# Moving a four-tap convolution of the queries from GpSimd to VectorE, one operation behind each block of own-token products

## The chip, the cores and the metric

The kernel runs as one program on the 8 cores of a Trainium2 chip. Every core computes the output rows of its own 64 tokens; the cores exchange nothing. A core has TensorE (PE, with its weight loads as PEld), VectorE (DVE), ScalarE (ACT), GpSimd (POOL) and SyncE (SP), which issues the DMA transfers. Each engine works through its own list of instructions in order, and the lists are tied together by semaphores. The metric is the device time of the slowest core in microseconds (us).

## The reference, cut to what matters

One layer of a hybrid encoder over 16 meta tokens and 512 frames of width 1024, all in float32. A layer norm is followed by one wide projection, whose columns feed two token mixers: sliding-window attention with sinks, and a gated delta rule in 8 heads of 128. Their outputs are gated, added and projected, and a SwiGLU feed-forward part follows, with layer norms between. The lines that the change touches are those which make the queries of the delta rule:

```python
qkv = jax.nn.silu(_causal_depthwise_conv(qkv, conv_w)).astype(jnp.float32)   # CONV_K = 4 taps per channel
qf, kf, vf = jnp.split(qkv, [G_QK, 2 * G_QK], axis=-1)
qf = _l2norm(qf.reshape(b, lp, G_HEADS, G_DK)) * (G_DK ** -0.5)
...
def step(s, xs):                                   # over chunks of tokens
    q_i, k_i, u_i, w_i, a_i, gl = xs
    v_new = u_i - jnp.einsum('bhcd,bhde->bhce', w_i, s)
    o = jnp.einsum('bhcd,bhde->bhce', q_i, s) + jnp.einsum('bhij,bhje->bhie', a_i, v_new)
    s = s * gl[..., None, None] + jnp.einsum('bhcd,bhce->bhde', k_i, v_new)
```

Only a core's own 64 tokens need queries, so the convolution of the queries works on a tile of 128 partitions by 8 heads by 64 tokens: four multiplications by a tap and three additions, seven operations over 128x512 elements. A silu follows.

## The kernel before, in words

**Stages.** The kernel first turns the layer-normed input into columns and projects keys and values for all tokens (line 802, PE at full width; DVE convolves them, lines 1474 and 1476). Then come the delta rule's chunks: one of 16 tokens and four of 128, of which the last holds the core's own tokens. They are called chunk 0 to chunk 4 here. Each runs in two groups g of four heads, through stages named by a letter: k (keys turned, ACT scales them into `ktok` and squares them, DVE sums the squares in `kss`, POOL takes a power, `knorm`), v (ACT scales `vtok`), d (decay factors: DVE writes `X` in line 1511, ACT takes the exponential into `dec` in line 1216, DVE scales `dec` in line 1543), g (key products, DVE lines 1525 to 1534), y and z in levels (the inverse of a triangular matrix, built by doubling: PE multiplies in line 983 or 1016, DVE works on the result in lines 1552, 1560 and 1624 to 1632, and PE goes on with that), s, p and t (new values and the new state, DVE lines 1571 to 1576, 1601 and 1604). In chunk 4 there are also q, w, r, o and f for the own tokens.

**Order.** `plan()` writes one list of steps. Every engine walks this list and does its own part of each step, so the position of a step in the list is its position in each engine's order. Between the delta stages `plan()` lays side work for the own tokens (`own_steps`): the columns of the queries (line 829, finished by DVE in `q_cols`), then blocks of 512 KB of weights (`grp`, line 859, four matmuls each), five groups of eight blocks: aq, gz, mgb, mga, wa. Behind a block there may stand a step of cost 0: a fold, an attention step, or a step of the queries. A step of cost 0 follows its block directly.

**The queries.** `q_cols` is multiplied by the taps on POOL (lines 1801 to 1804), in four steps, the first with one operation and the others with two. The last tells the semaphore `q_conv`. In the step `qtanh` ACT waits for it and takes the tanh of `q_own` into `q_tmp` (line 1329). In `qsilu` DVE waits for that and forms the silu with two operations (lines 1648 and 1649), and tells `q_ready`, which the stage q of chunk 4 and one load of SP wait for. These six steps stand behind the first six blocks of the group aq.

**The helper `step`** of an engine ends an operation with a semaphore and waits for it, so the next operation of the same engine starts when the first is written.

**Afterwards.** The stage f of chunk 4 gives the delta rule's output. SP waits for it before it issues the transfers of the bias and norm rows (`rows_sb`, line 778). The branch products, the output projection, a norm and the feed-forward part follow, with weights that come by DMA in blocks of 512 KB.

Of the kernel before, what the change touches and what calls it, by code (L numbers as in the profile page):

```python
# [9 lines left out]
ALU = mybir.AluOpType  # L10
# [3 lines left out]
P = 128  # L14
D = 1024
KT = D // P
# [3 lines left out]
OWN = SEQ // NCORES  # L20
# [10 lines left out]
GH, DK = 8, 128  # L31
CONV_K = 4
# [28 lines left out]
B_GROUPS = B_GQ + GH  # L61
# [37 lines left out]
COL_QCONV = COL_CONV + NKV * CONV_K  # L99
# [77 lines left out]
def own_steps():  # L177

    side = []
    for b in range(B_AKV, B_GROUPS):  # L180
        side += [(4 * (WKEYS if b < B_GQ else P), ("col", b, k)) for k in range(KT)] + [(0, ("colend", b))]
    att = [("values",)] + [("att", a, s) for a in range(NUNITS) for s in range(ATT_STEPS)]
    queries = [("qconv", i) for i in range(CONV_K)] + [("qtanh",), ("qsilu",)]
    first, last = GROUP_AT["gz", 0], GROUP_AT["wa", 0]
    free = (last - first) * KT - 1
    behind_att = [1 + m * (free - 1) // (len(att) - 1) for m in range(len(att))]
    for n in range(last + 1):
        for k in range(KT):
            side.append((BLOCK_COST, ("grp", n, k)))
            if k + 1 == FOLD_LAG and n:  # L190
                side.append((0, ("fold", n - 1)))
            if n < first and queries:
                side.append((0, queries.pop(0)))
            elif (n - first) * KT + k in behind_att:
                side.append((0, att.pop(0)))
        side.append((0, ("grpend", n)))
    assert not att and not queries
    return side
# [153 lines left out]
def build(nc, xseq, meta, wstream, consts, cols, rows, short, out):  # L352
    with ExitStack() as ctx:
# [25 lines left out]
        col = keep("col", [P, NCOLS])  # L379
# [181 lines left out]
        q_conv = sem("q_conv")  # L561
# [31 lines left out]
        def wait_taken(eng, *key):  # L593
            bank, before = use[key]
            eng.wait_ge(taken[bank], before + 1)
# [752 lines left out]
        def _(dve):  # L1348
# [289 lines left out]
            def col_tile(b):  # L1638
# [3 lines left out]
                dst = col_target(b)  # L1642
                take(nc.vector.tensor_tensor(dst, dst, ps[:, use["col", b][0], n + out_:2 * n], ALU.add), "col", b)

            def finish_queries():

                dve.wait_ge(q_tanh, 1)
                step(nc.vector.tensor_scalar(q_tmp[:], q_tmp[:], 0.5, 0.5, ALU.mult, ALU.add))
                nc.vector.tensor_tensor(q_own[:], q_own[:], q_tmp[:], ALU.mult).then_inc(q_ready, 1)
# [80 lines left out]
            for what, *at in steps:  # L1730
                if what == "kv":
                    convolve(at[0])
                elif what == "logits":
                    decay_logits()
                elif what == "decays":
                    wait_taken(dve, "decays")
                    step(nc.vector.tensor_scalar(neg_eg[:], eg[:, :, 0, :], -1.0, None, ALU.mult))
                elif what == "delta":
                    delta(*at)
                elif what == "colend":  # L1740
                    col_tile(at[0])
                elif what == "fold":
                    fold_result(at[0])
                elif what == "qsilu":
                    finish_queries()
                elif what == "att":
                    attention(*at)
                elif what == "grp" and at == [GROUP_AT["out", 0], 0]:
                    dve.wait_ge(rows_landed, 2 * 16 * (NROWS - R_BOUT))
                    dve.wait_ge(hs_landed, 2 * 16)  # L1750
                    step(nc.vector.scalar_tensor_tensor(out=hs[:], in0=hs[:], scalar=ALPHA, in1=rows_sb[:, 0, :],
                                                        op0=ALU.mult, op1=ALU.add))
                elif what == "grpend":
                    group_end(at[0])
                elif what == "mix":
                    mixed_variance(*at)
                elif what == "norm1":
                    late_norm(LN1)
                elif what == "norm2":
                    late_norm(LN2)  # L1760
                done = block_done(what, at)
                if done is not None:
                    split_lo(done + RING)

        @block.gpsimd
        def _(pool):
            count = [0]

            def step(ins):

                count[0] += 1
                ins.then_inc(pool_step, 1)
                pool.wait_ge(pool_step, count[0])

            def power(dst, src, exponent, semaphore, wait, value):
                pool.wait_ge(wait, value)
                nc.gpsimd.tensor_tensor(dst, src, exponent, ALU.pow).then_inc(semaphore, 1)  # L1777

            def norm_power(i):
                c = norm_tile(i)[2]  # L1780
                power(rstd[:c, i:i + 1], var_eps[:c, i:i + 1], minus_half[:c, 0:1], rstd_ready, var_ready, i + 1)

            def delta(stage_, n, g):
                c = rows_of(stage_, n)
                kind = stage_[0]
                if kind == "k":
                    power(knorm[:c, g], kss[:c, g], half[:c, 0:4], knorm_ready[g], kss_ready[g], n + 1)
                elif kind == "q":
                    power(rq[:, g], qss[:, g], minus_half[:, 0:4], rq_ready[g], qss_ready[g], 1)
                elif kind == "o":  # L1790
                    power(onorm[:, g], oss[:, g], minus_half[:, 0:4], onorm_ready[g], oss_ready[g], 1)

            def convolve_queries(i):

                at = COL_QCONV + GH * i
                taps = col[:, at:at + GH].unsqueeze(2).to_broadcast([P, GH, OWN])
                src = q_cols[:, :, i + 1:i + 1 + OWN]
                if i == 0:
                    for b in (B_GROUPS - 2, B_GROUPS - 1):
                        wait_taken(pool, "col", b)  # L1800
                    step(nc.gpsimd.tensor_tensor(q_own[:], src, taps, ALU.mult))
                    return
                step(nc.gpsimd.tensor_tensor(q_tmp[:], src, taps, ALU.mult))
                ins = nc.gpsimd.tensor_tensor(q_own[:], q_own[:], q_tmp[:], ALU.add)
                if i < CONV_K - 1:
                    step(ins)
                else:
                    ins.then_inc(q_conv, 1)

            pool.wait_ge(powers_ready, 1)  # L1810
            for i in range(NIN):
                norm_power(i)
            for what, *at in steps:
                if what == "delta":
                    delta(*at)
                elif what == "mix":
                    norm_power(*at)
                elif what == "qconv":
                    convolve_queries(at[0])


def constant_matrices():
# [96 lines left out]
```

## Time and profile before

| | |
|---|---|
| time before, median of 2 runs | 478.2 us (474.86 and 481.53) |
| profiled execution | 471.41 us |
| its span on the slowest core (core 0) | 469.6 us |
| spans of the eight cores | 459.4 to 469.6 us |
| PE busy | 422.7 us, 90% of the span, 3891 matmuls |
| DVE busy | 269.4 us, 57%, 559 instructions |
| ACT busy | 141.3 us, 30%, 297 |
| POOL busy | 27.1 us, 6%, 32 |
| moved by DMA | 84.74 MB, 180 GB/s in the mean |

The profile is of one execution, on its slowest core. Times are microseconds from the start of the span. A matmul's row shows its operands as tile names (`ps` is the accumulator memory). In a row of the timeline the first number is the start, the second the busy time of the rows merged into it, and the bracket at the end the idle time of that engine before it, with what ended it; without a bracket there was none worth naming. "issue" stands for time in which the engine waited for nothing that the profile shows. The chain of waits is followed back from the last instruction of the window, at each step to what released it. The granted clock of TensorE is given as a share of full speed: 1.00 is 2.4 GHz, 0.50 is 1.2 GHz, and values between are stretches with both.

### The profile page before, as it was taken

To read this page: it belongs to the slowest core of one execution; us is meant where nothing else is said; L and a number is where in the kernel's file an instruction comes from. 1 tells how busy PE (TensorE), PEld (TensorE's weight loads), DVE (VectorE), ACT (ScalarE), POOL (GpSimd) and SP (SyncE) were. 2 spreads that over 40 slices of the span, in tenths; PEclk is the share of its full clock that TensorE was granted. 3 is DMA by queue.
4 is the path that set the end of the run, shared out by engine and by line. 5 is a ranking of instruction groups with operands and counts; after the bars stand their busy time and mean duration, and the time that the engine had idled before them with its cause. 6 is when DMAs were issued, how large, how long until landed. Compare 5 with 4: busy or idle time off the path is not lost.

```text
span 469.6 us, 9446 instructions; the slowest of 8 cores (459.4 to 469.6 us)
## 1 busy us (share of the span) xinstructions
PE 422.7 (90%) x3891; PEld 319.5 (68%) x3891; DVE 269.4 (57%) x559; ACT 141.3 (30%) x297; POOL 27.1 (6%) x32
## 2 busy tenths in 40 slices
PE   7988999999999995999889988999999929999993
PEld 3888999988998785888666456765766517333561
DVE  4877656678567676667656676679658413000002
ACT  3656845383325651024002520353120000211100
POOL 0000000010000100001510100030000100000000
PEclk9999979999999798899899999999999978999997
DMA  7874312221123231123799852265628999999950
GB/s 195 254 266 104 100 46 91 91 88 47 51 87 113 75 112 61 47 88 140 246 305 359 304 202 100 68 259 198 252 91 279 313 283 346 324 331 342 315 221 22
DMA packets 24475, 84.74 MB, mean 180 GB/s; under 512 B 2849, under 2 KB 3489, under 8 KB 24433
## 3 DMA queue, kind: packets, MB, share of 16 engines
q1 hardware_dynamic: 24434, 84.15, 55.0%
q8 instruction: 31, 0.51, 0.4%
q14 instruction: 10, 0.08, 0.1%
HBM read 83.61 MB, written 0.26 MB: 179 GB/s over the span
## 4 chain that ended last, share of the span: by engine, by line
PE 52%; issue 18%; DVE 17%; ACT 5%; DMA 4%; SPq 1%; POOL 1%; POOLq 0%; DVEq 0%; ACTq 0%
PE ps L802 20%; PE ps L983 11%; PE ps L859 6%; PE ps L1016 6%; DMA rows_sb<-in_rows 2%; PE ps L829 2%; DMA xin<-in_xseq 1%; DVE Y L1532 1%; ACT vtok L1208 1%; DVE U L1525 1%; SPq L778 1%; PE ps L996 1%; PE ps L925 1%; DVE cacc L1476 1%; PE ps L896 1%
## 5 line engine op out<-in xcount | busy, mean ns | idle before, releaser
L802 PE MATMUL ps<-hT,whi 128*128 128x264 f32 x544 | 104.9, 293 | 3.3 <-DVE low_wst L1442 1.7
L802 PEld LDWEIGHTS ps<-hT,whi 128*128 128x128 f32 x544 | 85.5, 192 | 4.8 <-issue 2.2
L802 PE MATMUL ps<-hT,low_wst 128*128 128x264 f32 x272 | 78.1, 287 | 0.0
L802 PEld LDWEIGHTS ps<-hT,low_wst 128*128 128x128 f32 x272 | 52.1, 192 | 0.0
L1476 DVE SCALAR_TENSOR_TENSOR cacc<-cbuf,col,cacc 128x528 f32<-128x528 f32 x48 | 36.9, 769 | 1.7
L1442 DVE TENSOR_TENSOR low_wst<-wst,whi 128x1024 fp32r<-128x1024 f32 x29 | 35.2, 1221 | 3.4 <-ACT whi L1137 3.2
L983 PEld LDWEIGHTS ps<-X,U 64*64 64x64 f32 (+1 forms) x672 | 22.6, 134 | 16.6 <-issue 15.2
L983 PE MATMUL ps<-X,U 64*64 64x64 f32 (+1 forms) x672 | 26.3, 221 | 7.6 <-DVE X L1534 7.1
L829 PE MATMUL ps<-hT,whi 128*128 128x256 f32 (+1 forms) x96 | 30.6, 343 | 0.9 <-ACT cbuf L1171 0.9
L1137 ACT ACTIVATE whi<-wst 128x1024 fp32r<-128x1024 f32 x29 | 30.2, 1051 | 0.0
L1671 DVE TENSOR_TENSOR hid<-sgate,ps 128x256 f32<-128x256 f32 (+1 forms) x6 | 2.4, 399 | 42.8 <-ACT sgate L1256 42.8
L1171 ACT ACTIVATE cbuf<-ps,col 128x528 f32<-128x528 f32 x16 | 11.2, 698 | 51.2 <-PE ps L802 51.2
L829 PE MATMUL ps<-hT,low_wst 128*128 128x256 f32 (+1 forms) x96 | 26.3, 298 | 0.0
L983 PE MATMUL ps<-Y 64*64 64x64 f32 x512 | 21.4, 237 | 4.2 <-issue 3.7
L1777 POOL TENSOR_TENSOR knorm<-kss,half 128x4 f32<-128x4 f32 (+1 forms) x10 | 10.1, 1010 | 251.9 <-DVE kss L1514 251.9
L983 PEld LDWEIGHTS ps<-Y 64*64 64x64 f32 x512 | 19.3, 149 | 6.0 <-issue 5.7
L1552 DVE TENSOR_TENSOR Y<-ps,cst 128x128 f32<-128x128 f32 (+2 forms) x46 | 12.8, 279 | 17.4 <-PE ps L983 14.1
L829 PEld LDWEIGHTS ps<-hT,whi 128*128 128x128 f32 x96 | 19.5, 203 | 2.8 <-issue 2.0
L1474 DVE TENSOR_SCALAR cacc<-cbuf,col 128x528 f32<-128x528 f32 x16 | 7.9, 495 | 21.4 <-ACT cbuf L1171 15.0
L829 PEld LDWEIGHTS ps<-hT,low_wst 128*128 128x128 f32 x96 | 19.5, 203 | 0.7 <-issue 0.7
L1240 ACT ACTIVATE stage<-ps 128x512 f32<-128x512 f32 (+1 forms) x13 | 7.1, 547 | 42.7 <-PE ps L859 42.6
L1560 DVE TENSOR_TENSOR X<-X,ps 128x128 f32<-128x128 f32 (+1 forms) x44 | 12.4, 281 | 13.1 <-PE ps L983 11.9
(277 smaller groups left out, 705.6 us busy)
## 6 DMA issues: line engine op xcount, KB each, us to landing
wst<-in_wstream SPq DMA_DIRECT2D x68, 512.0 KB, 5.5
more_h<-in_wstream SPq DMA_DIRECT2D x25, 512.0 KB, 10.3
more_kv<-in_wstream SPq DMA_DIRECT2D x22, 512.0 KB, 9.4
more_whi<-in_wstream SPq DMA_DIRECT2D x18, 512.0 KB, 16.8
more_work<-in_wstream SPq DMA_DIRECT2D x8, 512.0 KB, 14.5
more_att<-in_wstream SPq DMA_DIRECT2D x6, 512.0 KB, 12.9
more_ktok<-in_wstream SPq DMA_DIRECT2D x4, 512.0 KB, 12.9
xin<-in_xseq SPq DMA_DIRECT2D x3, 512.0 KB, 10.5
```

Source lines behind the costliest of these rows:

```text
L802: mm = nc.tensor.matmul(dst, w, v[:, k, at:at + n], start=start and m == 0, stop=stop and m == 2)
L829: mm = nc.tensor.matmul(dst, w, hT[:, :, k, at:at + n], start=(k == 0 and m == 0), stop=(k == KT - 1 and m == 1))
L859: mm = nc.tensor.matmul(ps[OWN * h:OWN * (h + 1), bank, 0:wide], acts[:, per * k + t, :], w[:, (2 * t + h) * wide:(2 * t + h + 1) * wide], ...
L983: mm = nc.tensor.matmul(dst, lhs, rhs, start=True, stop=True)
L1016: mm = nc.tensor.matmul(dst, lhs, rhs, start=True, stop=True)
L1137: nc.scalar.activation(whi[:, b % RING, :], raw_block(b), ACT.Copy).then_inc(w_hi, 1)
L1171: nc.scalar.activation(dst, ps[:, bank:bank + 2, 0:HALF], ACT.Identity, bias=col[:, COL_KV + j:COL_KV + j + 1]).then_inc(taken[bank], 1)
L1442: nc.vector.tensor_tensor(low_block(b), raw_block(b), whi[:, b % RING, :].bitcast(F32), ALU.subtract).then_inc(w_lo, 1)
L1476: ins = nc.vector.scalar_tensor_tensor(out=acc, in0=src, scalar=tap, in1=acc, op0=ALU.mult, op1=ALU.add)
L1552: take(tt(blocks(heads(Y, g, c, w)), src, blocks(pairs), ALU.mult), *key)
L1560: take(tt(old, old, new, ALU.subtract), *key)
L1777: nc.gpsimd.tensor_tensor(dst, src, exponent, ALU.pow).then_inc(semaphore, 1)
```

## The change

The seven operations of the convolution go from POOL's list to DVE's, with the same operands. Each is a step of its own now, so there are seven `qconv` steps in place of four, and `qtanh` and `qsilu` follow behind them. They stand one behind each block, as before: the first eight behind the eight blocks of aq, and `qsilu` behind the first block of gz. Nothing on PE and on SP changes its place. The wait of POOL for the last two column tiles is gone (DVE writes those tiles itself, earlier in its own order); a wait of DVE on its own operation stands behind each of the seven.

```diff
-    queries = [("qconv", i) for i in range(CONV_K)] + [("qtanh",), ("qsilu",)]
+    queries = [("qconv", i) for i in range(2 * CONV_K - 1)] + [("qtanh",), ("qsilu",)]
...
-            if n < first and queries:
+            if queries:
                 side.append((0, queries.pop(0)))
-            elif (n - first) * KT + k in behind_att:
+            if (n - first) * KT + k in behind_att:
                 side.append((0, att.pop(0)))
...
+            def convolve_queries(m):
+
+                tap = (m + 1) // 2
+                at = COL_QCONV + GH * tap
+                taps = col[:, at:at + GH].unsqueeze(2).to_broadcast([P, GH, OWN])
+                src = q_cols[:, :, tap + 1:tap + 1 + OWN]
+                if m == 0:
+                    step(nc.vector.tensor_tensor(q_own[:], src, taps, ALU.mult))
+                elif m % 2:
+                    step(nc.vector.tensor_tensor(q_tmp[:], src, taps, ALU.mult))
+                else:
+                    ins = nc.vector.tensor_tensor(q_own[:], q_own[:], q_tmp[:], ALU.add)
+                    if tap < CONV_K - 1:
+                        step(ins)
+                    else:
+                        tell(ins, q_conv, 1)
...
+                elif what == "qconv":
+                    convolve_queries(at[0])
...
-                for b in (B_GROUPS - 2, B_GROUPS - 1):
-                    wait_taken(pool, "col", b)
-                    step(nc.gpsimd.tensor_tensor(q_own[:], src, taps, ALU.mult))
...
-                step(nc.gpsimd.tensor_tensor(q_tmp[:], src, taps, ALU.mult))
-                ins = nc.gpsimd.tensor_tensor(q_own[:], q_own[:], q_tmp[:], ALU.add)
...
-                elif what == "qconv":
-                    convolve_queries(at[0])
```

**First place: DVE at the last levels of the inverse in chunk 2.** `X` and `XT` are the inverse as it grows, `Y` is the product that PE multiplies next. Before:

```order
L1628 STREAM_TRANSPOSE XT<-X 64x4x64
L1552 TENSOR_TENSOR Y<-ps,cst 128x4x32 x2
L1560 TENSOR_TENSOR X<-X,ps 128x4x32
L1632 STREAM_TRANSPOSE XT<-X 32x4x32 x2
L1560 TENSOR_TENSOR X<-X,ps 128x4x32
L1632 STREAM_TRANSPOSE XT<-X 32x4x32 x2
L1567 TENSOR_SCALAR XT<-ps 64x4x64 x2
L1571 TENSOR_TENSOR Y<-ps,neg_eg 128x512
L1573 TENSOR_TENSOR vtok<-vtok,Y 128x512
L1571 TENSOR_TENSOR Y<-ps,neg_eg 128x512
```

And now:

```order
L1628 STREAM_TRANSPOSE XT<-X 64x4x64
L1656 TENSOR_TENSOR q_own<-q_own,q_tmp 128x512
L1552 TENSOR_TENSOR Y<-ps,cst 128x4x32 x2
L1560 TENSOR_TENSOR X<-X,ps 128x4x32
L1632 STREAM_TRANSPOSE XT<-X 32x4x32 x2
L1560 TENSOR_TENSOR X<-X,ps 128x4x32
L1632 STREAM_TRANSPOSE XT<-X 32x4x32 x2
L1654 TENSOR_TENSOR q_tmp<-q_cols,col 128x512
L1567 TENSOR_SCALAR XT<-ps 64x4x64 x2
L1571 TENSOR_TENSOR Y<-ps,neg_eg 128x512
L1573 TENSOR_TENSOR vtok<-vtok,Y 128x512
L1656 TENSOR_TENSOR q_own<-q_own,q_tmp 128x512
```

Operations 3, 4 and 5 of the seven have come in here. Operations 1 and 2 stand in the same way ahead of the pairs of line 1552 at two earlier levels. Operation 6 stands between the two operations of line 1576, where the two of the silu stood before.

**Second place: DVE at the change from chunk 2 to chunk 3.** `dec` and `state` are the decay factors and the state of the delta rule, `aqT` the folded group aq. Before:

```order
L1517 TENSOR_TENSOR rho<-rk_64,beta 128x4
L1543 TENSOR_TENSOR dec<-dec,rho 128x512 x2
L1601 TENSOR_TENSOR state<-state,eg 128x512
L1604 TENSOR_TENSOR state<-state,ps 128x512
L1601 TENSOR_TENSOR state<-state,eg 128x512
L1604 TENSOR_TENSOR state<-state,ps 128x512
L1657 TENSOR_TENSOR aqT<-ps,col 128x512
```

And now (line 1674 is the line 1657 of before):

```order
L1517 TENSOR_TENSOR rho<-rk_64,beta 128x4
L1656 TENSOR_TENSOR q_own<-q_own,q_tmp 128x512
L1543 TENSOR_TENSOR dec<-dec,rho 128x512 x2
L1601 TENSOR_TENSOR state<-state,eg 128x512
L1604 TENSOR_TENSOR state<-state,ps 128x512
L1665 TENSOR_SCALAR q_tmp<-q_tmp 128x512
L1666 TENSOR_TENSOR q_own<-q_own,q_tmp 128x512
L1601 TENSOR_TENSOR state<-state,eg 128x512
L1604 TENSOR_TENSOR state<-state,ps 128x512
L1674 TENSOR_TENSOR aqT<-ps,col 128x512
```

Operation 7 stands ahead of the two of line 1543 now, and the two operations of the silu between the two groups of the state.

**Third place: ACT, from the last level of the inverse in chunk 2 to the decay factors of chunk 3.** `stage` is the sum of the group aq on its way to the fold.

```order
 L1221 ACTIVATE Y<-ps 64x4x64 x2
-L1329 ACTIVATE q_tmp<-q_own 128x512
 L1201 ACTIVATE ktok_122<-ps,eg 128x128 x4
 L1203 ACTIVATE Y<-ps 128x512
...
 L1208 ACTIVATE vtok<-ps,knorm 128x128 x8
 L1216 ACTIVATE dec<-ps 128x512
+L1329 ACTIVATE q_tmp<-q_own 128x512
 L1240 ACTIVATE stage<-ps 128x512
 L1216 ACTIVATE dec<-ps 128x512
```

The tanh of the queries has moved from behind the inverse of chunk 2 to between the two groups of decay factors of chunk 3.

## Rows read from the trace of the kernel before

**Rows 1.** The page, part 4: shares of the chain of waits by engine.

```profile
PE 52%; issue 18%; DVE 17%; ACT 5%; DMA 4%; SPq 1%; POOL 1%; POOLq 0%; DVEq 0%; ACTq 0%
```

**Rows 2.** Spans and granted clock of the two longest cores.

```profile
core 0: 469.6 us, clock 0.953
...
core 3: 469.3 us, clock 0.957
```

**Rows 3.** Timeline of POOL, core 0: first and last operation of the convolution.

```profile
227.79 1.05 POOL L1801 TENSOR_TENSOR q_own<-q_cols,col 128x512 f32<-128x512 f32 x1 [12.21 <-DVE q_cols L1643]
...
234.99 1.27 POOL L1804 TENSOR_TENSOR q_own<-q_own,q_tmp 128x512 f32<-128x512 f32 x1
```

**Rows 4.** Timeline of DVE, core 0, where the operations go in and come out.

```profile
232.44 0.29 DVE L1552 TENSOR_TENSOR Y<-ps,cst 128x128 f32<-128x128 f32 x1 [1.45 <-PE ps L983]
...
238.67 0.29 DVE L1552 TENSOR_TENSOR Y<-ps,cst 128x128 f32<-128x128 f32 x1 [0.70 <-PE ps L983]
...
242.39 0.62 DVE L1552 TENSOR_TENSOR Y<-ps,cst 128x128 f32<-128x128 f32 x2
...
250.10 0.89 DVE L1567 TENSOR_SCALAR XT<-ps 64x256 f32<-64x256 f32 x2 [2.48 <-PE ps L1016]
...
253.94 0.69 DVE L1571 TENSOR_TENSOR Y<-ps,neg_eg 128x512 f32<-128x512 f32 x1 [0.68 <-PE ps L1016]
...
256.11 0.43 DVE L1648 TENSOR_SCALAR q_tmp<-q_tmp 128x512 f32<-128x512 f32 x1
256.57 0.69 DVE L1649 TENSOR_TENSOR q_own<-q_own,q_tmp 128x512 f32<-128x512 f32 x1
...
259.02 0.69 DVE L1513 TENSOR_REDUCE kss<-Y 128x4 f32<-128x512 f32 x1 [0.43 <-ACT Y L1203]
...
264.89 0.69 DVE L1543 TENSOR_TENSOR dec<-dec,rho 128x512 f32<-128x512 f32 x1 [2.51 <-ACT dec L1216]
```

**Rows 5.** Timeline of PE: core 0, then cores 1, 4 and 6.

```profile
227.53 0.88 PE L983 MATMUL ps<-X,U 64*64 64x64 f32 x16 [2.15 <-DVE X L1534]
...
231.64 1.15 PE L983 MATMUL ps<-X,U 64*64 64x64 f32 x32
...
244.94 1.24 PE L983 MATMUL ps<-Y,XT 64*64 64x64 f32 x17 [1.51 <-issue]
...
276.72 0.68 PE L983 MATMUL ps<-X,U 64*64 64x64 f32 x16 [1.46 <-DVE X L1534]
...
221.81 0.68 PE L983 MATMUL ps<-X,U 64*64 64x64 f32 x16 [2.15 <-DVE X L1534]
...
224.61 1.15 PE L983 MATMUL ps<-X,U 64*64 64x64 f32 x32
...
239.94 1.32 PE L983 MATMUL ps<-Y,XT 64*64 64x64 f32 x32 [0.28 <-issue]
...
227.80 0.86 PE L983 MATMUL ps<-X,U 64*64 64x64 f32 x16 [2.15 <-DVE X L1534]
```

**Rows 6.** Instructions of line 1216 on ACT: its table loads (duration in ns, first and last start).

```profile
L1216 ACT ACT_TABLE_LOAD  x2: 1283/1283/1283, 101.0 to 166.4; - x2
```

**Rows 7.** Chain of waits, core 0, at the change from chunk 2 to chunk 3.

```profile
265.28 0.50 ACT dec L1216
...
265.87 0.70 DVE dec L1543
...
266.60 0.70 DVE state L1601
...
269.49 0.70 DVE aqT L1657
...
276.12 0.46 DVE X L1534
```

**Rows 8.** Busy time by stretch, core 0: PE, PEld, DVE, ACT, POOL, granted clock, DMA share, GB/s.

```profile
229.00:232.00 3.00, 3.00 (x37) 1.58 (x35) 1.47 (x4) 0.00 (x0) 2.84 (x3) 0.62 1.01 322
```

**Rows 9.** Chain of waits, core 0, behind the end of the delta rule.

```profile
375.02 10.72 DMA rows_sb<-in_rows
```

## What the change should do to the time

> **What bounds the kernel now.** The page's part 4 comes first: PE holds 52% of the chain of waits, DVE 17%, POOL 1% [rows 1]. So POOL is no bound, and what is taken from it pays only where somebody waits for it. POOL's convolution runs from 227.79 to 236.26 us [rows 3], and nothing in the chain waits for it: its 1% stands for the powers of the norms. Taking these seven operations off POOL is worth nothing by itself, and the question is what they cost on DVE.
>
> In the chunks of the delta rule PE and DVE work alternately: DVE makes an operand, PE multiplies, DVE waits for the product. The timeline of DVE [rows 4] shows where DVE waits for PE, with the wait in brackets, and where it doesn't. The chain of waits at the change from chunk 2 to chunk 3 [rows 7] shows the other kind of place: from the second operation on `dec` at 265.87 us to the transpose that ends at 276.58 us DVE works without a pause, and PE waits 1.46 us for that transpose [rows 5]. There each further operation on DVE, or anything that lets it start later, moves the end. Core 0 and core 3 are the longest, 469.6 and 469.3 us [rows 2]; the kernel's time hangs on them.
>
> **The change, part by part.** The price of one convolution operation on DVE: an operation of 128x512 elements in float32 on two tiles took 0.69 us (line 1649 [rows 4]), and with the wait behind it the next starts 0.72 us after it (on `dec`, 265.87 to 266.60 in the chain [rows 7]). Bounds: 0.43 us, the operation with one tile and two constants [rows 4], and 1.27 us, POOL's own time for an addition [rows 3]. I take 0.72, since line 1649 has the same form.
>
> - Operation 1 goes ahead of the pair at 232.44 us, where DVE waits 1.45 us: hidden. Operation 4 (2.48 us of waiting at 250.10) and operation 7 (2.51 us at 264.89) too [rows 4]. If that cover were gone, each would cost its 0.72.
> - Operations 2 and 5 meet waits of 0.70 and 0.68 us (238.67 and 253.94 [rows 4]): 0.72 less that leaves 0.02 and 0.04, with some latency 0.05 each. The first is swallowed by the stall of the next point, so I count 0.05 for the two.
> - Operation 3 goes ahead of the pair at 242.39 us, where DVE has no wait [rows 4]. So PE gets this operand 0.72 us later. But PE then stops in the middle of the next level: after 15 of 32 matmuls it stands 1.51 us, with nothing that the profile shows as the cause [rows 5]. Four other cores stop behind the same matmul for 0.69 to 1.51 us and core 3 for 1.24; cores 4 and 5, with waits of 0.28 and 0.47 us, do not [rows 5]. The stop has a fixed place in PE's list and falls where the DMA engines are busy to 1.00 and more of their time [rows 8], so I read it as PE's instructions arriving late. If their transfer was asked for well before, it ends when it did, and operation 3 costs nothing on the two longest cores. If not, it costs 0.72. I take 0. The Trainium skill (Runtime: NRT & Kernel Launch, section Instruction fetch mechanics) has each engine's instructions refilled in blocks while it executes the block before, with the cost of a block's border mostly hidden. By that there would be no stop to hide behind, and the sum would be 2.45 us in place of 1.73; the trace speaks for the stop.
> - Operation 6 stands in place of the silu's two operations, between the two of line 1576. The silu took 0.46 + 0.72 = 1.18 us there [rows 4], so this stretch gets 0.46 us shorter. Nothing comes of it: DVE next waits for ACT's square (0.43 us at 259.02 [rows 4]), which hangs on PE. A gain of at most 0.43 is the other bound.
> - The tanh moves on ACT from a place where ACT had waited for the next product anyway to a place between the two exponentials of the decay factors. There ACT is the chain: 0.50 us from each operation of 128x512 to the next [rows 7], and DVE starts the second operation on `dec` when ACT is through (265.87). So +0.50 us. Bounds: 0, if ACT kept up, and 0.50 + 2 x 1.28 if tanh and exponential took turns in ACT's table. Line 1216 loads its table at 101.0 and 166.4 us only [rows 6], and the tanh stood between its uses, so no load is due.
> - The silu's two operations move between the two groups of the state, into DVE's stretch without a pause [rows 7]: +1.18 us, and PE's next transposed operand is that much later. Bounds: 0.43 + 0.43 and 2 x 0.72.
> - Nothing moves on PE or SP, so no transfer is moved past another. POOL's removed wait for the column tiles held nothing up: behind it in POOL's list stands `knorm`, 24 us later.
>
> Sum: 0.05 + 0 + 0.50 + 1.18 = **1.73 us** on the longest cores; what is behind it follows later by as much. From chunk 3 on PE and DVE go on taking turns, and the end of the delta rule starts SP's transfers of the rows, of which the last, issued at 375.02 us, takes 10.72 us to land and lets the output projection go on [rows 9]. The profiled execution would go from 471.4 to 473.1 us. That execution stands 1.4% under the median of the runs shown, 478.2 us. Against the median the forecast is 478.2 + 1.7 = **479.9 us**, 0.4% slower.
>
> **The rivals.**
>
> *TensorE's clock falls at the new wait (slower).* In chunk 3 PE would wait longer ahead of the second group's first product: 1.46 + 1.73 = 3.2 us in all, about 1.0 of it for `aqT` (through at 270.19 us [rows 7], with some 0.7 us of other work of PE between) and 2.2 for the transpose. At the same step of chunk 2 PE waits 2.15 us on every core. Behind that wait the first 16 matmuls took 0.88 us on core 0 and 0.86 on core 6, and 0.68 on the other six [rows 5]: the granted clock on core 0 was 0.62 between 229 and 232 us [rows 8], so largely at the level of 1.2 GHz. From that step to the next level core 0 took 231.64 - 227.53 = 4.11 us and core 1 224.61 - 221.81 = 2.80: a price of 1.31 us. Behind waits of 1.46 us no core shows it. For it speaks that the new wait is as long as those that did it on two of eight cores; against it, that six kept the clock. The time: 478.2 + 1.7 + 1.3 = 481.2 us.
>
> *The operations on DVE are not covered (slower).* The place is the inverse of chunk 2. It decides there if PE waits for DVE at each level, so that the waits in rows 4 are only the way of one operand and not slack. Then each of the seven costs 0.72 us: 5.0 us more, 478.2 + 6.7 = 484.9 us. Against it: the cover at operations 1, 4 and 7 is two to three times an operation.
>
> *The loss is swallowed (not slower).* The place is the transfer of the rows [rows 9]: if the DMA engines, busy all the time there, deliver the rows when the blocks queued ahead are through, whenever SP issues them, and those blocks are not later, the projection starts as before. It decides if the queue ahead is longer than the 1.7 us. With the 0.43 us at operation 6 it may come out between 477.8 and 478.2 us. Against it: the blocks ahead go out as PE frees their slots, and PE is late by the same 1.7 us.
>
> *It doesn't do what it says.* The order shows all seven on DVE and none on POOL; I give this nothing.
>
> **How the numbers follow.** The forecast gets 0.50, the clock 0.22, the swallowed loss 0.15, the uncovered operations 0.08, and 0.05 is left for what I don't see. The forecast's own range is 478.7 to 480.9: at one end no cost of the tanh, 0.86 for the silu and the 0.43 of operation 6 gained; at the other operation 3 bare and 1.44 for the silu. The range goes from the swallowed loss to the clock, 477.8 to 481.2 us, and both ends move with the executions: the two runs shown lie 3.3 us either side of their median, and the profiled one 6.8 below. I take 473 to 485.5 us, which leaves the rest out. A measurement of this kernel can tell about 2%, 9.6 us, from no change. No case reaches that. What the spread of the executions may feign gives 0.03 for faster by over 2% and 0.04 for slower; 0.93 for within.
>
> **What would show it.** In the profile after: POOL without the three lines; seven operations of 0.69 us on DVE; waits of DVE of about 0.7 us less at operations 1, 4 and 7 and none at 2 and 5; PE's stop after 15 matmuls shorter by 0.7 us (if it keeps its length, operation 3 is bare); the second operation on `dec` 0.5 us later behind the first; DVE without a pause from there, longer by 1.18 us; PE's wait ahead of the second group's first product in chunk 3 near 2.2 us, and the granted clock behind it. The prediction falls if the stretch between `dec` and that transpose grows by less than a microsecond, if ACT loads a table at the tanh, or if the rows land no later in relation to the end of chunk 2.

## The result and the profile after

The changed kernel takes 475.41 us (median of 43 runs), the kernel before 472.97 us in the same series (42 runs). The ratio is 1.0059 with a 95% interval of 1.0037 to 1.0082, so 1.75 to 3.9 us slower. In this longer series before's median lies 5 us under the 478.2 of the two runs that the forecast started from, and so the 475.41 lies under the forecast's 479.9, inside its range. The ratio, and what follows, leave out executions and cores that were disturbed (longer, at a lower granted clock from the start, whatever the kernel); only in e4 and e11 such cores are counted in chunk 3, where they agree with the others.

The shares of the chain of waits, part 4 of the page after, hardly moved against [rows 1]:

```profile
PE 51%; issue 18%; DVE 18%; ACT 5%; DMA 3%; SPq 2%; POOL 1%; POOLq 0%; DVEq 0%; ACTq 0%
```

Nor does a pair of single executions show the loss: the longest core of the profiled execution is shorter than core 0 of before [rows 2]. Spans and granted clock of the changed kernel's cores 0 and 6:

```profile
core 0: 466.3 us, clock 0.968
...
core 6: 466.5 us, clock 0.967
```

The reason lies in chunk 2, where TensorE's stops make one core differ from another by more than the change: from chunk 2's first k-power to chunk 3's, the eight cores took 45.5 to 52.1 us before and 45.6 to 49.8 after (means 47.97 and 47.69). So the study goes by the next stretch, from chunk 3's first power to chunk 4's, which hardly varies: 47.4 us on six cores before and 47.8 on cores 0 and 3. It is read from the starts of `knorm` on POOL. Timeline of POOL (start, duration, engine, line, operation, in brackets the wait ahead), core 4 of before, then cores 4 and 0 of after:

```profile
254.03 1.01 POOL L1777 TENSOR_TENSOR knorm<-kss,half 128x4 f32<-128x4 f32 x1 [24.21 <-DVE kss L1514]
...
301.41 1.01 POOL L1777 TENSOR_TENSOR knorm<-kss,half 128x4 f32<-128x4 f32 x1 [44.31 <-DVE kss L1514]
```

```profile
256.75 1.01 POOL L1796 TENSOR_TENSOR knorm<-kss,half 128x4 f32<-128x4 f32 x1 [44.93 <-DVE kss L1514]
...
305.72 1.01 POOL L1796 TENSOR_TENSOR knorm<-kss,half 128x4 f32<-128x4 f32 x1 [45.91 <-DVE kss L1514]
...
255.79 1.01 POOL L1796 TENSOR_TENSOR knorm<-kss,half 128x4 f32<-128x4 f32 x1 [42.79 <-DVE kss L1514]
...
306.29 1.01 POOL L1796 TENSOR_TENSOR knorm<-kss,half 128x4 f32<-128x4 f32 x1 [47.43 <-DVE kss L1514]
```

Core 4 went from 47.38 to 48.97 us, core 0 to 50.50. After the change two cores (4 and 6) stand at 48.97 and 48.98, the other six at 50.09 to 50.52. So there are two parts: **1.58 us on every core, and 1.1 to 1.6 us more on six of eight.** The stretches of the delta rule ahead of it and behind it differ by no more than they scatter. (The 1.58 us counts from the 47.4 us of six cores; cores 0 and 3 began 0.4 us higher.)

**The first part** is on DVE and ACT. Timeline of DVE, core 0, answering [rows 4]: convolution operations 1, 2, 3 and 7, the two operations on `dec`, and the stretch behind them:

```profile
227.89 0.69 DVE L1652 TENSOR_TENSOR q_own<-q_cols,col 128x512 f32<-128x512 f32 x1
...
234.93 0.69 DVE L1654 TENSOR_TENSOR q_tmp<-q_cols,col 128x512 f32<-128x512 f32 x1
...
239.48 0.69 DVE L1656 TENSOR_TENSOR q_own<-q_own,q_tmp 128x512 f32<-128x512 f32 x1
240.21 0.62 DVE L1552 TENSOR_TENSOR Y<-ps,cst 128x128 f32<-128x128 f32 x2
...
258.21 0.69 DVE L1656 TENSOR_TENSOR q_own<-q_own,q_tmp 128x512 f32<-128x512 f32 x1
260.68 0.69 DVE L1543 TENSOR_TENSOR dec<-dec,rho 128x512 f32<-128x512 f32 x1 [1.77 <-ACT dec L1216]
262.17 0.69 DVE L1543 TENSOR_TENSOR dec<-dec,rho 128x512 f32<-128x512 f32 x1 [0.80 <-ACT dec L1216]
262.89 0.69 DVE L1601 TENSOR_TENSOR state<-state,eg 128x512 f32<-128x512 f32 x1
263.62 0.69 DVE L1604 TENSOR_TENSOR state<-state,ps 128x512 f32<-128x512 f32 x1
264.34 0.43 DVE L1665 TENSOR_SCALAR q_tmp<-q_tmp 128x512 f32<-128x512 f32 x1
264.80 0.69 DVE L1666 TENSOR_TENSOR q_own<-q_own,q_tmp 128x512 f32<-128x512 f32 x1
265.41 0.68 DVE L1601 TENSOR_TENSOR state<-state,eg 128x512 f32<-128x512 f32 x1
```

The convolution lies in DVE's waits: operation 7 shortened the wait ahead of the first `dec` from 2.51 [rows 4] to 1.77 us. Two things lie bare. The second operation on `dec` starts 1.49 us behind the first, where it was 0.98 ([rows 4, 7]: 264.89 and 265.87), 0.51 more; and the silu's two operations hold DVE from 264.34 to 265.41, 1.07 us. Together that is 1.58. The cause of the first stands in the timeline of ACT, core 0: the tanh (line 1329) between the exponentials of the two groups, 0.52 us from its start to the next operation.

```profile
259.96 0.61 ACT L1216 ACTIVATE dec<-ps 128x512 f32<-128x512 f32 x1
260.44 0.65 ACT L1329 ACTIVATE q_tmp<-q_own 128x512 f32<-128x512 f32 x1
260.96 0.62 ACT L1240 ACTIVATE stage<-ps 128x512 f32<-128x512 f32 x1
261.44 0.63 ACT L1216 ACTIVATE dec<-ps 128x512 f32<-128x512 f32 x1
```

**The second part** is TensorE's clock. Timeline of PE, core 0, then core 4, answering the 1.46 us at 276.72 in [rows 5]: the wait for `aqT`, the wait for the transposed operand, and the work behind it:

```profile
267.64 0.73 PE L1037 MATMUL ps<-akT,aqT 64*128 64x144 f32 x4 [0.85 <-issue]
...
274.07 0.68 PE L983 MATMUL ps<-X,U 64*64 64x64 f32 x16 [2.14 <-DVE X L1534]
274.61 1.46 PE L983 MATMUL ps<-Y 64*64 64x64 f32 x32
276.00 1.98 PE L859 MATMUL ps<-more_h,own 128*64 128x512 f32 x4
```

```profile
275.04 0.68 PE L983 MATMUL ps<-X,U 64*64 64x64 f32 x16 [2.14 <-DVE X L1534]
275.58 1.32 PE L983 MATMUL ps<-Y 64*64 64x64 f32 x32
276.84 1.08 PE L859 MATMUL ps<-more_h,own 128*64 128x512 f32 x4
```

Both cores wait 2.14 us. On core 4 the next four matmuls of 128x512 take 1.08 us, on core 0 1.98. The windows (busy time of PE, PEld, DVE, ACT, POOL, then granted clock, DMA share, GB/s) of core 0, then of core 4:

```profile
276.00:279.00 3.00, 3.00 (x12) 0.89 (x10) 0.90 (x3) 0.00 (x0) 0.00 (x0) 0.50 0.07 11
```

```profile
275.00:278.00 3.00, 2.96 (x53) 2.03 (x54) 2.21 (x8) 0.72 (x2) 0.00 (x0) 1.00 0.48 190
```

The clock stood at its lower level, 1.2 GHz, on core 0 and at 2.4 GHz on core 4.

### The profile page after: what moved, and what is told of

It is laid out like the page before. It is cut to its first block, busy times and chain, and to the rows that moved or that the text cites. A ratio compares the mean times of both kernels' runs of the same rounds, so it can differ in the third digit from the quotient of the medians.

```text
span 466.5 us, 9446 instructions; the slowest of 8 cores (463.4 to 466.5 us)
## 1 busy us (share of the span) xinstructions
PE 418.3 (90%) x3891; PEld 316.2 (68%) x3891; DVE 274.2 (59%) x566; ACT 141.2 (30%) x297; POOL 19.0 (4%) x25
## 4 chain that ended last, share of the span: by engine, by line
PE 51%; issue 18%; DVE 18%; ACT 5%; DMA 3%; SPq 2%; POOL 1%; POOLq 0%; DVEq 0%; ACTq 0%
PE ps L802 20%; PE ps L983 11%; PE ps L859 6%; PE ps L1016 6%; DMA rows_sb<-in_rows 2%; PE ps L829 2%; DMA xin<-in_xseq 2%; DVE Y L1532 1%; ACT vtok L1208 1%; DVE U L1525 1%; SPq L778 1%; PE ps L925 1%; DVE cacc L1476 1%; PE ps L996 1%; PE ps L896 1%
## 5 line engine op out<-in xcount | busy, mean ns | idle before, releaser
L802 PEld LDWEIGHTS ps<-hT,low_wst 128*128 128x128 f32 x272 | 52.0, 191 | 0.0
L983 PEld LDWEIGHTS ps<-X,U 64*64 64x64 f32 (+1 forms) x672 | 23.9, 141 | 17.6 <-issue 16.2
L983 PE MATMUL ps<-X,U 64*64 64x64 f32 (+1 forms) x672 | 27.6, 229 | 8.3 <-DVE X L1534 7.8
L829 PE MATMUL ps<-hT,whi 128*128 128x256 f32 (+1 forms) x96 | 29.3, 330 | 0.9 <-ACT cbuf L1171 0.9
L829 PEld LDWEIGHTS ps<-hT,low_wst 128*128 128x128 f32 x96 | 18.6, 194 | 0.7 <-issue 0.7
```

What stands on the lines that cost most here:

```text
L802: mm = nc.tensor.matmul(dst, w, v[:, k, at:at + n], start=start and m == 0, stop=stop and m == 2)
L829: mm = nc.tensor.matmul(dst, w, hT[:, :, k, at:at + n], start=(k == 0 and m == 0), stop=(k == KT - 1 and m == 1))
L983: mm = nc.tensor.matmul(dst, lhs, rhs, start=True, stop=True)
```

## The experiments

Theory A: the convolution on DVE is hidden; the late tanh and silu cost 1.58 us in chunk 3's chain, and the longer wait that they make brings TensorE's clock down on most cores. Rivals: the convolution's own place costs the time; the further 1.1 to 1.6 us is not the clock; an earlier wait or thinner work brings the clock down.

Chunk 3 (first k-power to first k-power of chunk 4) in all kernels, us, from the starts of `knorm` on each core:

| kernel | cores at full clock | cores where it fell |
|---|---|---|
| before | 47.4 (six), 47.8 (two) | none |
| changed | 48.97, 48.98 (two) | 50.09 to 50.52 (six) |
| e1: only tanh and silu late | 48.89, 48.91 (two) | 50.19 to 50.47 (six) |
| e2: only the convolution on DVE | 47.37 to 47.39 (seven), 47.77 (one) | none |
| e4: tanh and silu later still | 47.30 to 47.33 (all) | none |
| e3: changed, wait filled with 14 | 50.07 to 50.09 (all) | none |
| e5: changed, wait filled with 9 | 48.96 to 48.98 (all) | none |
| e11: changed, wait filled with 3 | 48.96, 48.97 (all) | none |
| e8: changed, the wait before it filled | 48.96 (one) | 50.19 to 50.51 (seven) |
| e6: changed, tanh early | 48.44 to 48.46 | 49.98, 50.01 |

**Which half of the change costs: e1 and e2.** e1 leaves the convolution on POOL, but in the changed kernel's order of steps:

```diff
-    queries = [("qconv", i) for i in range(CONV_K)] + [("qtanh",), ("qsilu",)]
+    queries = [("qconv", i) for i in range(2 * CONV_K - 1)] + [("qtanh",), ("qsilu",)]
...
+                elif m % 2:
+                    step(nc.gpsimd.tensor_tensor(q_tmp[:], src, taps, ALU.mult))
```

> The convolution stays on POOL, one operation per step, and only the tanh and the silu move to the places that they have in the changed kernel. Theory A (the late tanh and silu, and TensorE's clock behind the longer wait, are the whole cost): from the first knorm of chunk 3 to that of chunk 4 the cores need 49.0 us, or 50.1 to 50.5 where the clock falls behind the wait of 2.1 us, against 47.4 before, so as in the changed kernel; time against the kernel before +1.5 to +3 us. Theory B (the seven operations on DVE in chunk 2 are what costs): that stretch may be longer, but chunk 2 is not, and the time is within 1 us of the kernel before.

e2 is the changed kernel with the old list of six steps, so that tanh and silu stand where they did:

```diff
-    queries = [("qconv", i) for i in range(2 * CONV_K - 1)] + [("qtanh",), ("qsilu",)]
+    queries = [("qconv", i) for i in range(CONV_K)] + [("qtanh",), ("qsilu",)]
...
-                    convolve_queries(at[0])
+                    for m in range(max(0, 2 * at[0] - 1), 2 * at[0] + 1):
+                        convolve_queries(m)
```

> The convolution runs on DVE, but in four steps behind the first four blocks (1, 2, 2 and 2 operations), so that tanh and silu stand where they stood before. Theory A: chunk 3 needs 47.4 us again on all cores, with TensorE at full clock behind its wait of 1.46 us. In chunk 2 the pairs cost more than single operations: 1.44 us against waits of 0.70, none and 2.48, so up to 0.74 + 1.44 us, of which PE's stop in the middle of a level takes back 0.7 to 1.5 where it occurs; time 0 to +1.5 us. Theory B: +2.5 us or more, with the loss in chunk 2.

e1 took 473.78 us, ratio 1.0031 (0.9991 to 1.0071); e2 474.93, ratio 0.9997 (0.9955 to 1.0038). By the whole time the two are not told apart. By chunk 3 they are: e1 has all of the change's loss there, clock included, and e2 none. In chunk 3 the engine that convolves makes no difference; the two steps that the longer list pushes back make all of it.

**Later still: e4.** The changed kernel with the tanh behind the sixth and the silu behind the seventh block of the first group gz, past the change of chunks:

```diff
-    queries = [("qconv", i) for i in range(2 * CONV_K - 1)] + [("qtanh",), ("qsilu",)]
+    queries = [("qconv", i) for i in range(2 * CONV_K - 1)]
...
+            if n == first and k in (5, 6):
+                side.append((0, ("qtanh",) if k == 5 else ("qsilu",)))
```

> The changed kernel, with the tanh behind the sixth and the silu behind the seventh block of gz, where ACT is idle and DVE waits 1.86 us in chunk 3. Theory A: all of the loss goes: chunk 3 47.4 us on all cores, TensorE's wait 1.46 us and its clock 1.00 behind it, time within 0.7 us of the kernel before. Theory B: chunk 3 47.4 us, but the time +1 us or more from chunk 2.

473.34 us, ratio 0.9997 (0.9963 to 1.0031), chunk 3 at 47.3 us: with seven operations on DVE, the loss is gone as soon as those two steps stand where DVE waits. So the place is the cause, not that they are late.

**The parts of the 1.58 us: e6.** The tanh where it was before, the silu's two operations at the changed kernel's late place:

```diff
-    queries = [("qconv", i) for i in range(2 * CONV_K - 1)] + [("qtanh",), ("qsilu",)]
+    queries = [("qconv", i) for i in range(CONV_K)] + [("qtanh",), None, None, None, ("qsilu",)]
...
+                at = queries.pop(0)
+                if at:
+                    side.append((0, at))
...
+                    for m in range(max(0, 2 * at[0] - 1), 2 * at[0] + 1):
+                        convolve_queries(m)
```

> The convolution on DVE in four steps of 1, 2, 2 and 2 operations and the tanh where they stood before; only the silu's two operations stay at the changed kernel's late place between the two groups of the state. Theory A (tanh and silu each lie bare in the chain): chunk 3 is longer by the silu's 1.08 to 1.18 us alone, so 48.5 to 48.6 us on cores that keep TensorE's clock, 49.6 to 50.1 on those that don't; the time is 1.1 to 2.4 us over before. Rival B (ACT is off the path there, the tanh cost nothing, and the silu's operations are the whole 1.58 us): chunk 3 takes 49.0 us on cores that keep the clock, as with the change.

No ratio (one run counts). Of the five cores that count three kept the clock, at 48.44 to 48.46 us, and two did not, at 49.98 and 50.01. So the silu costs 48.45 - 47.38 = 1.07 us and the tanh 48.97 - 48.45 = 0.52: both lie bare, and the rival of an idle ACT falls. On these five cores TensorE waits 0.33 to 0.34 us for `aqT` and still 2.14 us for the transposed operand, so the tanh lengthens the first wait, and the silu alone makes the second as long as it is in the changed kernel.

**Is the rest the clock: e3, e5, e11.** The changed kernel with matmuls that nobody reads in TensorE's wait of 2.14 us in chunk 3, 14, 9 or 3 of them (the edit with 9):

```diff
                 elif what == "delta":
                     delta(*at)
+                    if tuple(at) in (('y1', 3, 0),):
+                        keep_busy(9, bank=0)
```

> The changed kernel, with 14 matmuls of 128x128 that nobody reads laid on PE between the first and the second group's first product of chunk 3, where it waits 2.14 us. Theory A: the granted clock stays 1.00 behind that wait on all eight cores, and chunk 3 needs 49.0 us on each (the cores at 50.1 to 50.5 come down); time +1.6 us against the kernel before in place of +2.8. If the clock were not the cause, chunk 3 stays at 50.1 to 50.5 us on most cores. If the added matmuls get in the way, it is longer than 49.0 on all.

The clock held on all eight cores, but chunk 3 took 50.08 us, not 49.0: a miss of mine in size. Timeline of PE, core 0 of e3, where L886 are the added matmuls (two records each):

```profile
273.32 3.39 PE L886 MATMUL ps<-cst 128*128 128x128 f32 x28
276.64 0.68 PE L983 MATMUL ps<-X,U 64*64 64x64 f32 x16
277.16 1.36 PE L983 MATMUL ps<-Y 64*64 64x64 f32 x32
```

They last 3.32 us to the product behind them where 2.21 were free, so they overhang by 1.1 us and give the clock's gain away again (475.71 us, ratio 1.0061, 1.0020 to 1.0103). The same with nine:

> The changed kernel with 9 matmuls of 128x128 that nobody reads in TensorE's wait ahead of the second group's first product in chunk 3, in place of 14 in the run before this: 14 took 3.32 us from the first to the product behind them, 0.237 us each, and the free stretch is 2.82 - 0.61 = 2.21 us, so 9 (2.13 us) end just before the operand comes. Theory A (the tanh and the silu lengthen the chain by 1.58 us, and the rest is the clock that falls at the wait of 2.14 us): the granted clock stays at 1.00, and chunk 3, from one k-power to the next, takes 48.9 to 49.1 us on all eight cores, against 47.4 before and 50.1 to 50.5 on six cores of the changed kernel; the time is 1.6 us over before, about 1.2 under the changed kernel. Rival B (the further 1.1 to 1.5 us is not the clock, and the 50.08 us with 14 matmuls was it again, not their overhang of 1.1): about 50.1 us again.

48.96 to 48.98 us on all eight cores, as Theory A said, and 50.1 on none. Timeline of PE, core 7:

```profile
275.35 2.27 PE L886 MATMUL ps<-cst 128*128 128x128 f32 x18
277.56 0.68 PE L983 MATMUL ps<-X,U 64*64 64x64 f32 x16
278.10 1.33 PE L983 MATMUL ps<-Y 64*64 64x64 f32 x32
```

The ratio to before is 1.0027 (0.9982 to 1.0073), about 1.3 us, near the 1.58 us that are left, though its interval is too wide to tell. Then with three:

> The changed kernel with 3 unread matmuls at the start of TensorE's wait of 2.14 us in chunk 3, so that about 1.45 us of it stay idle, as long as the same wait before the change. Theory A (it is the length of this wait that brought the clock down): the clock holds on all eight cores, as behind the wait of 1.46 us before, and chunk 3 takes 48.9 to 49.1 us. Rival B (the work ahead of it in chunk 3, later and thinner than before, brings the clock down, whatever the wait's length): it falls on several cores again, 50.1 to 50.5 us there.

Chunk 3 took 48.96 or 48.97 us on every core. Timeline of PE, core 4:

```profile
271.24 0.94 PE L886 MATMUL ps<-cst 128*128 128x128 f32 x6
273.45 0.68 PE L983 MATMUL ps<-X,U 64*64 64x64 f32 x16 [1.27 <-DVE X L1536]
273.99 1.32 PE L983 MATMUL ps<-Y 64*64 64x64 f32 x32
```

The work ahead of the wait is the changed kernel's, only 1.27 of its 2.14 us stay idle, and the clock holds. So the length of that one wait is what brought it down here.

**Is it the wait before: e8.** Three unread matmuls ahead of the scores, in the wait of 0.85 us for `aqT`, and nothing in the wait of 2.14:

```diff
                     a, s = at
+                    if a == s == 0:
+                        keep_busy(3, bank=0)
```

> The changed kernel with 3 matmuls of 128x128 that nobody reads (0.7 us) in TensorE's wait of 0.86 us ahead of the scores in chunk 3; the wait of 2.14 us, 3 us later, stays. Theory A (the clock fell on six of eight cores in chunk 3, and on few in chunk 2 behind as long a wait, since in chunk 3 TensorE has idled 0.86 us shortly before): the clock falls on at most three of eight cores; chunk 3 takes 49.0 us on the others. Rival B (the wait of 2.14 us decides alone): it falls on about six of eight again, chunk 3 at 50.1 to 50.5 us there.

Theory A falls here: the clock fell on seven of eight cores. Timeline of PE, core 0:

```profile
268.86 0.94 PE L886 MATMUL ps<-cst 128*128 128x128 f32 x6
269.79 0.73 PE L1037 MATMUL ps<-akT,aqT 64*128 64x144 f32 x4
...
276.23 1.12 PE L983 MATMUL ps<-X,U 64*64 64x64 f32 x16 [2.14 <-DVE X L1536]
277.11 1.95 PE L983 MATMUL ps<-Y 64*64 64x64 f32 x32
```

So the fall doesn't hang on the earlier wait.

**Giving the clock back in the kernel before: e7, e9, e12.** Behind chunk 1's wait of 2.28 us the clock fell on all eight cores in the kernels before and after alike. The kernel before, with nine unread matmuls in that wait and nine in chunk 2's:

```diff
+                    if tuple(at) in (('y1', 1, 0), ('y1', 2, 0)):
+                        keep_busy({('y1', 1, 0): 9, ('y1', 2, 0): 9}[tuple(at)], bank={('y1', 1, 0): 2, ('y1', 2, 0): 2}[tuple(at)])
```

> The kernel before, with 9 matmuls of 128x128 that nobody reads in the waits ahead of the second group's first product in chunk 1 (2.28 us) and chunk 2 (2.15 us). Behind the first of them the granted clock fell on all eight cores in every profile so far, behind the second on none to three. Theory A (the clock is what a wait of that length costs beyond itself, and filling it gives that back): the first 16 and the next 32 matmuls behind both waits take 0.68 and 1.32 us, chunk 1 takes 47.7 to 48.2 us in place of 49.1 to 50.7, and the time is 1.2 to 1.8 us (0.3 to 0.4%) below before. Rival B (in chunk 1 TensorE stops for about 1 us behind those matmuls in any case, its instructions arriving late, so the clock falls there anyway or the stop grows by what is gained): chunk 1 stays at 49.1 to 49.5 us and the time within 0.3 us of before.

Timeline of PE, chunk 1: core 4 of before, then core 0 of e7:

```profile
173.83 0.68 PE L983 MATMUL ps<-X,U 64*64 64x64 f32 x16 [2.27 <-DVE X L1534]
175.51 1.76 PE L983 MATMUL ps<-Y 64*64 64x64 f32 x32 [0.99 <-issue]
```

```profile
172.96 2.27 PE L886 MATMUL ps<-cst 128*128 128x128 f32 x18
175.30 0.68 PE L983 MATMUL ps<-X,U 64*64 64x64 f32 x16
176.98 1.15 PE L983 MATMUL ps<-Y 64*64 64x64 f32 x32 [0.99 <-issue]
```

TensorE stops for 0.99 us in both, as Rival B had it, but alone that stop doesn't bring the clock down. Chunk 1 took 47.83 to 47.85 us on seven cores, where it had been 49.1 to 50.7. On the eighth (49.09) the slow matmuls begin only behind a later stop, of 1.85 us. The same kernel twice more for its time, between them the changed kernel with all three waits filled:

> The kernel before with 9 unread matmuls in each of the waits of chunks 1 and 2, a second time, for its time: in its first profile chunk 1 took 47.84 us on seven cores and 49.09 on one, against 49.1 to 50.7 before, but too few of its runs were undisturbed for a ratio. Theory A (what the clock gave back in the chunks reaches the end): 1.3 to 2 us under before, a ratio of 0.996 to 0.997. Rival B (it is given back later, where cores wait for the transfer of the rows): within 0.5 us of before.

> The changed kernel with 9 unread matmuls in each of the waits of chunks 1, 2 and 3. Theory A (each part adds up: 1.58 us for the late tanh and silu, nothing for the clock in chunk 3, and 1.4 us back from chunk 1): chunk 1 at 47.8, chunk 3 at 49.0 us on all cores, and the time within 0.5 us of before, 2.5 to 3 us under the changed kernel. Rival B (what chunk 1 gives back is lost by the end): 1.2 to 1.6 us over before.

> The kernel before with 9 unread matmuls in each of the waits of chunks 1 and 2, a third time, since too few runs of the first two were undisturbed for a ratio. Chunk 1 took 47.84 us on seven of eight cores in both, against 49.1 to 50.7 before, and chunk 2 on average 45.4 and 45.8, against 48.0 before and 46.4 to 48.2 in the other kernels. Theory A (the clock's 1.4 us in chunk 1 are given back, and some of chunk 2's stops with them): 1.4 to 3.5 us under before, a ratio of 0.993 to 0.997. Rival B (what the chunks gain is waited for again at the transfer of the rows): within 0.5 us of before.

The filled kernel before took 472.27 us in e12, ratio 0.9958 (0.9903 to 1.0012); its three runs that count in e7 and e9 took 467.43, 465.35 and 468.76 us beside 469.36 to 473.17 of before. All point to less than before, in e12 by 2 us, but the interval holds 1, so the whole time doesn't settle it; chunk 1's stretch does (47.8 to 48.1 us on seven, seven and six of eight cores). Chunk 2 came down too, to 45.4, 45.8 and 46.0 us on average (46.4 to 48.2 in the kernels without the fill), which is more than the few cores explain whose clock had fallen there; why was not tried. The filled changed kernel (e10) had chunk 1 at 47.8 us on seven cores and chunk 3 at 48.95 to 48.98 on all; its two runs that count, 469.02 and 470.00 us, stand beside a single one of before, so whether it is level with before stays open.

## Why the prediction was right or wrong

**Right: what the change costs on DVE and ACT.** The runs show no worth of POOL's relief and no cost of the convolution's seven operations: with these on DVE and the tanh and silu out of the way, e4's interval leaves room for 1.7 us faster to 1.5 us slower. The tanh was put at 0.50 us and measured 0.51 to 0.52; no table was loaded for it. The silu was put at 0.46 + 0.72 = 1.18 and measured 1.07: behind its second operation the next one starts after 0.61 us (264.80 to 265.41), not 0.72. The trace before had this already: the operation behind line 1649 starts 0.61 us after it (256.57 [rows 4] to 257.18), and the 0.72 was read at an operation on `dec`. So the sum, 1.73, is 1.58.

**Right, with a condition: operation 3.** On core 0 PE now waits 1.22 us ahead of that level where it waited 0.49, and then stops 0.96 us after 15 matmuls where it stopped 1.51 [rows 5]. On cores 3 and 6 the stop after 15 is gone. Timeline of PE after, core 0, then core 6:

```profile
240.60 0.65 PE L983 MATMUL ps<-Y,XT 64*64 64x64 f32 x15 [1.22 <-issue]
242.21 0.81 PE L983 MATMUL ps<-Y,XT 64*64 64x64 f32 x17 [0.96 <-issue]
...
244.27 1.56 PE L983 MATMUL ps<-Y,XT 64*64 64x64 f32 x32 [0.78 <-issue]
```

Wait and stop together average 1.32 us over the eight cores before and 1.39 after, so a later operand mostly ate into the stop. On cores 4 and 5, which had no stop, the wait grew by 0.36 and 0.51 us. Chunk 2's own time scatters too much to show either. In e2, with two operations at that place, the wait is 1.94 us on all cores but two (1.61, 1.88) and no core stops in the middle: with 1.45 us of operations nothing of the stop is left. By the rule of the Trainium skill (Runtime: NRT & Kernel Launch, section Instruction fetch mechanics), that the cost of a block's border is mostly hidden, there would have been no stop for operation 3 to hide in; the trace before has one of 0.69 to 1.51 us on six of eight cores. That the stop is a refill was not shown.

**Wrong: the clock's chance.** The step that failed is the forecast's choice to leave the clock out of the sum and give it 0.22 as a rival. It was the likelier course. The rival's mechanism held as worked out: the waits came out at 0.85 and 2.14 us (put at 1.0 and 2.2), and the price at 1.1 to 1.6 us (put at 1.31). With it the loss is 1.58 + 1.1 to 1.6 = 2.7 to 3.2 us, where the ratio gives 2.8; the bare sum of 1.73 lies just under its interval's lower end of 1.75. That 475.41 us lies inside the range of 473 to 485.5 us speaks for no step: the range was drawn from the scatter of the executions. Two things made the chance too small.

- It was read from one place. Chunk 2's wait of 2.15 us had brought the clock down on two of eight cores. The same step of chunk 1, with 2.27 to 2.28 us, had done it on all eight in the same trace (the 32 matmuls behind it took 1.76 to 1.97 us, against 1.15 in e7, where the wait is filled), and I had not looked at it.
- Two of eight per core is not the kernel's chance: its time is that of its slowest core, and with a chance of 0.25 on each, taken as independent, the clock would fall on at least one of eight with 1 - 0.75^8 = 0.90. A fall counts only on a core that is, or by it becomes, the slowest, so by this estimate the kernel's chance lay between 0.25 and 0.90, in any case above 0.22.

**Not seen: a swallowed loss.** The rows' transfer did not give the time back: from chunk 4's first k-power to the operation on DVE that waits for the rows the eight cores took 75.9 us on average in both kernels (73.3 to 78.0 before, 75.0 to 76.6 after), and what was lost in chunk 3 stands in the ratio. The uncovered operations did not come either. Three signs that the prediction named for its forecast came as named (the wait near 2.2 us, `dec` 0.5 us later, no table load). The granted clock behind that wait, which it named too, is the sign that spoke for the rival.

## What to carry to other kernels

When a list of steps gets longer, price the steps that it pushes back, not only those that it adds: here seven operations cost nothing that the runs could see, and three others, moved by three places, cost 1.58 us, and moving them by some more places cost nothing again. A wait that grows on TensorE costs its length and perhaps the clock behind it; look in the trace at every wait of that length, on all cores, and remember that the slowest core sets the time. Where such a wait can't be taken out, unread matmuls hold the clock, but only as many as end before the operand comes.

## What the runs showed of the hardware

- Behind the same step of the program, waits of 1.27 to 1.28 and 1.45 to 1.46 us never brought the clock down in chunk 3 (e11; before, e2, e4). Waits of 2.14 to 2.15 us did so in chunk 3 on 6, 6 and 7 of 8 cores (changed, e1, e8) and on 2 of 5 in e6; waits of 2.15 us in chunk 2 did so on 0, 1 and 3 of 8 in the first three kernels, on 2 in before and on 4 in e5; waits of 2.27 to 2.28 us in chunk 1 did so on all eight (before, changed, e1, e2, e8). Why less often in chunk 2 than in chunk 3, at the same length, stays open; the wait of 0.85 us ahead of it in chunk 3 is not the reason (filled in e8, the clock fell on 7 of 8).
- A fall costs 1.1 to 1.6 us in chunk 3 and 1.1 or more in chunk 1 (48.9 to 50.7 us in before and changed, against 47.84 filled). It is not only the 16 and 32 products behind the wait: the blocks that stand next in PE's list are slow too (1.98 us in place of 1.08 for four matmuls of 128x512).
